# Four one-hot products of a gate block become two of twice the size, in a mixer-and-retrieval step on one Trainium2 core

## The chip, the cores and the metric

The kernel runs on one core of a Trainium2 chip. The metric is device time in microseconds from the start to the end of one execution; the time of the kernel before is the median of three. Engine names as in the profile: PE is TensorE, PEld its weight load, DVE is VectorE, ACT is ScalarE, POOL is GpSimd, SP is SyncE.

## What is computed

One layer of a decoder trunk over 592 tokens (16 meta and 512 prompt tokens, 8 samples of 8), width 1024: norm, one input projection into a short-convolution branch and a chunked state-space branch, their merge, an output projection, and then a product-key retrieval over 16384 single-neuron experts. The change lies in the retrieval:

```python
s = jnp.einsum('thik,hink->thin', q, sub_keys)           # 8 heads, two halves, 128 keys each
s_top, i_top = lax.top_k(s, 16)
cand = s_top[:, :, 0, :, None] + s_top[:, :, 1, None, :]
best_s, best_c = lax.top_k(cand.reshape(..., 256), 16)
i1, i2 = ...                                             # the two key numbers of each pick
eid = i1 * 128 + i2
g = jax.nn.softmax(best_s, axis=-1)
act = jax.nn.gelu(jnp.einsum('thkd,td->thk', u_tab[eid], tb))
out = jnp.einsum('thk,thkd->td', g * act, v_tab[eid])
```

## The kernel before

160 of the 576 kept tokens (NS) are served by gathering their experts' rows. The other 416 (ND) are served densely: for each of 128 first keys, PE multiplies a unit of 128 experts by all 416 tokens (`activations(m)`, m counting the units), ACT applies gelu, and later the products are gated and multiplied by the second table. For the dense part a gate matrix of 128 by 128 is needed per token: entry (i1, i2) is the pick's softmax weight, and it is built as a product of two one-hot matrices on PE.

This happens in 26 blocks (NB) of 16 tokens (TB). The picks lie on the 128 partitions (one pick each), so for one block DVE writes, in two buffers by turns (`par`), three planes of 16 tokens by 128 keys in 16-bit floats: the one-hot of one key (`oh_a`), the one-hot of the other key times the first part of its weight, and the same times the second part of the weight (`oh_w`; the weight is split in two 16-bit parts, in `partb`). Then PE does 32 small matmuls (`gates(b, ...)`, line 1050), ACT copies the result out (`gates_out`, L1490), and SP stores it to DRAM (L614). Between the gates of two blocks PE does one or two `activations` units, by turns: `UB` is [1, 2, 1, 2, ...] with two neighbours of 2 in the middle. One unit is 24 matmuls (L994).

On DVE the order is written out by hand: `one_hots(b + 1)` with the row products (`row_dot`, L2042) that are due in block b, one or two by turns (`DOTS_B`). One `row_dot` multiplies a gathered row in `ug` by the token's row in PSUM. `one_hots(b)` waits until the gates of block b - 2 are done (`s_gm`), since it reuses their buffer. PE waits for `s_oh` before the gates of a block.

POOL does, for each unit m, the low part of its weights (`w_lo`, L704, both inputs in SBUF, 128 by 1024 fp32). It waits until PE has used unit m - 2, whose buffer it writes, and PE waits for it (`s_w`) before unit m. Behind it on POOL's queue stand the gathers of rows that come after unit m (`gathers_after(m)`, indirect DMAs, L696). In the stretch of the gate blocks there is none, one or two of them behind a unit. By the program, two stand behind units 86, 89, 92, 95, 98, 102, 106, 109, 112, 115 and 118, and none behind the unit that follows such a pair.

ACT's `picks_out` writes the keys and the weight's first part into `keyb` and `partb` from PSUM, and DVE's `parted_weights` writes the second part; each runs once per 128 tokens.

Of the kernel before, what the change touches and what calls it, by code (L numbers as in the profile page):

```python
# [5 lines left out]
ALU = mybir.AluOpType  # L6
ACT = mybir.ActivationFunctionType
# [4 lines left out]
F16 = mybir.dt.float16  # L12
U32 = mybir.dt.uint32

P = 128
D = 1024
# [30 lines left out]
ND = TK - NS  # L47
T_ROWS, T_HALF = TK - P, TK - P - HALF
TT = [(T_ROWS, PH)] + [(t, PH) for t in range(0, T_HALF, P)] + [(T_HALF, PH // 2)]
assert T_HALF % P == 0 and T_HALF <= ND  # L50
TB = 16
TW_ = TB // 2
NB = ND // TB
# [31 lines left out]
PART = float(2 ** 15)  # L85
# [121 lines left out]
def trunk(nc, xT, x_rows, units, keys, cols, heads, hist_a, hist_s, ssm_in, rows_u, rows_v,  # L207
# [6 lines left out]
    with ExitStack() as ctx:  # L214
        def at(name, off, shape, dt=F32):
            n = 2 if dt in (BF16, F16) else 4
            for s in shape[1:]:
                n *= s
            assert base + off + n <= end, (name, off + n, end - base)
            return nc.alloc_sbuf_tensor_at(name, shape, dt, offset=base + off)  # L220
# [22 lines left out]
        ident = const("ident", [P, P])  # L243
# [19 lines left out]
        R_XS = R_RING + (RAW + 4) * 4 * D  # L263
# [95 lines left out]
        pick = tk("pick", [P, 3, PH * TOPK])  # L359

        R_UG = R1 + 2 * 4 * NKEYS * SB
# [9 lines left out]
        assert lpos[0] <= R_HT  # L371

        mid, mpos = stack(R_MA)
        keyb = mid("keyb", [P, 2, ND], F16)
        partb = at("partb", R_UG + 5 * 4 * D, [P, 2, ND], F16)
        assert R_UG + 5 * 4 * D + 4 * ND <= R_X
        wrest = mid("wrest", [P, ND])
        iota2 = at("iota2", A_CAUSAL, [P, P, 2], F16)
# [9 lines left out]
        stacked = (fold if SPREAD == 4 else fold2)[:]  # L388
        e_hi = [e_hi0[:], e_hi1[:], w_hi[:, 1, :], w_hi[:, 0, :]]

        oh_a = at("oh_a", R_XS, [P, 2, TW_, P, 2], F16)
        oh_w = at("oh_w", R_XS + 4 * TB * P, [P, 2, 2, TW_, P, 2], F16)
        gt = at("gt", R1, [P, 2, NKEYS, SB])

        p_hi = [at("p_hi0", R1, [P, GI, ND], F32R), at("p_hi1", R_HT, [P, GI, ND], F32R)]
# [7 lines left out]
        ps = ctx.enter_context(nc.psum_tensor("ps", [P, 8, 512], F32))  # L403
# [6 lines left out]
        S3, S0, S1, S2 = (ps[:, 4 + i, :] for i in range(4))  # L410
# [102 lines left out]
        s_eq = sem("one_hots_compared")  # L513
        s_oh = sem("one_hots_ready")
# [198 lines left out]
        def _(pe):  # L713
            mm = pe.matmul
# [104 lines left out]
            for n in range(N_RAW, U_PARK + 1):  # L819
                if n > N_RAW:  # L820
                    tile(n, n, h_hi, h_lo)
                c = n - U_XBC - TURN0
# [4 lines left out]
                if 0 <= c < NC:  # L827
                    t0, w = CHUNKS[c]
                    last = pe.transpose(S0[0:w, 0:P], dq[:, t0:t0 + w], ident[:])
                    if c == NC - 1:  # L830
                        last = mm(S0[w:2 * w, 0:P], dq[:, t0:t0 + w], ident[:], start=True, stop=True)
                    last.then_inc(s_dT, 1)
                elif c == NC:
                    mm(S0[:, 0:HEADS * NE], ones[0:HEADS, :], bde[:].rearrange("p h e -> p (h e)"),
                       start=True, stop=True).then_inc(s_dT, 1)
# [4 lines left out]
            for c, (t0, n) in enumerate(CHUNKS):  # L840
                sample = c == NC - 1
                for g in range(GROUPS):
# [5 lines left out]
                    if ys < 0:  # L848
# [5 lines left out]
                        for j in range(4):  # L854
                            last = pe.transpose(S3[0:n, j * P:(j + 1) * P], xs[:, 4 * g + j, ch], ident[:])
# [23 lines left out]
                    for j in range(4):  # L879
                        last = pe.transpose(S3[0:n, j * P:(j + 1) * P], xs[:, 4 * g + j, ch], ident[:])  # L880
# [7 lines left out]
                    for h in range(HPG):  # L888
# [3 lines left out]
                        else:  # L892
                            p0 = h % 2 * HEADDIM
                            mm(S1[p0:p0 + HEADDIM, h // 2 * n:(h // 2 + 1) * n], xh, wT[0:n, h, 0:n],  # L894
                               start=True, stop=True)
                    if sample:
                        for hb in range(2):
                            k = 2 * g + hb
                            pe.wait_ge(s_pl[k % 3], 16 * (k // 3 + 1))
                        cmf = cm[:].rearrange("p b r -> p (b r)")  # L900
                        for j, b in enumerate(STORED):
                            last = mm(S2[j % 2 * n:(j % 2 + 1) * n, :], cmf[:, b * TS:(b + 1) * TS],  # L902
                                      prev[:, (2 * g + j // 4) % 3, j % 4, :],
                                      start=j < 2, stop=j >= DEC_B - 2)
                    else:
                        for j in range(4):
                            last = mm(S2[:, j * n:(j + 1) * n], state[:, g, j * P:(j + 1) * P], Cg,  # L907
                                      start=True, stop=True)
# [4 lines left out]
                    if sample:  # L913
                        pe.wait_ge(s_ysb, g + 1)
                        for j in range(4):
                            last = mm(S0[:, j * n:(j + 1) * n], ysb[:, j * P:(j + 1) * P], fold2[:],
                                      start=True, stop=True)
                        last.then_inc(s_yT, 1)

                        for q_ in range(4):  # L920
# [4 lines left out]
                            for a in range(2):  # L925
                                half = slice(a * n // 2, (a + 1) * n // 2)
                                last = mm(pair_banks[q_ % 2][:, a, :], bTm[half, 4 * a + q_, :], xde[half, :],
                                          start=True, stop=True)
# [19 lines left out]
            for g in range(1, GROUPS):  # L948
                n = U_AO + 2 * g
# [68 lines left out]
            def picks(j):  # L1018

                pe.wait_ge(s_scs, min(j + 2, len(TT)))  # L1020
                pe.wait_ge(s_pk, j + 1)
                parts = [slice(0, P)] if TT[j][1] == PH else [slice(0, HALF), slice(HALF, P)]
                for i in range(3):
                    for p_ in parts:
                        n = p_.stop - p_.start
                        last = mm(S0[p_, i * P:i * P + n], pick[p_, i, 0:n], ident[p_, p_], start=True, stop=True)
                last.then_inc(s_pkT, 1)

            turn_rows(0, g_sum[:], h_rows)
# [13 lines left out]
            def gates(b, par, first):  # L1043
                pe.wait_ge(s_oh, b + 1)
                if not first:
                    pe.wait_ge(s_gt, b)
                for j in range(TB):
                    a, c = divmod(j, 2)
                    for i in range(2):
                        last = mm(ps[:, 4 + j // 4, j % 4 * P:(j % 4 + 1) * P], oh_a[:, par, a, :, c],  # L1050
                                  oh_w[:, par, i, a, :, c], start=i == 0, stop=i == 1)
                last.then_inc(s_gm, 1)

            for m in range(M_TOP, M_LEAD):
# [31 lines left out]
            for u in range(KT):  # L1086
                m = NKEYS + (NG - 1) * KT + u
                expert_unit(m, m % HS_, (L0 + m) // 2, (p_hi[1], p_lo[1]), 0)
                if u == 1:
# [4 lines left out]
                    for k in range(KT):  # L1094
                        last = mm(turned_spread[:, k], osb_x[:, k * P:(k + 1) * P], stacked, start=True, stop=True)
# [11 lines left out]
        def _(act):  # L1107
# [73 lines left out]
            for i in range(2):  # L1181
                a, b = slice(i * HEADS, (i + 1) * HEADS), slice(i * TS, (i + 1) * TS)
# [24 lines left out]
            for j in range(CT + 1):  # L1207
                if j < CT:
                    n = U_XBC + j
# [12 lines left out]
                if j == 0:  # L1222
                    act.wait_ge(s_sp, 1)
                    act.activation(dq[64:96, :], dq[0:32, :], ACT.Exp).then_inc(s_de, 1)
                    first, rest = to_end(0, T_END), to_end(T_END, T - T_END)
# [4 lines left out]
                if j:  # L1230
                    i = j - 1
# [6 lines left out]
                c = j - TURN0  # L1238
# [30 lines left out]
            for c, (t0, n) in enumerate(CHUNKS):  # L1269
                sample = c == NC - 1  # L1270
                for g in range(GROUPS):
# [9 lines left out]
                    if not sample:  # L1281
                        for i in range(2):
                            half = slice(i * HEADDIM, (i + 1) * HEADDIM)
                            spread_cum = ps[half, 6:8, :].rearrange("p a (h i q) -> p a h i q", h=2, i=2)[:, :, :, i, :]
                            last = act.activation(ysb[half, :].rearrange("p (a h q) -> p a h q", a=2, h=2),
                                                  spread_cum, ACT.Exp)
# [173 lines left out]
            def picks_out(j):  # L1460

                act.wait_ge(s_pkT, j)
                n = min(P, ND - TT[j][0])
                here = slice(TT[j][0], TT[j][0] + n)
                turned_picks = S0[:, 0:3 * P].rearrange("p (a t) -> p a t", a=3)[:, :, 0:n]
                act.activation(keyb[:, :, here], turned_picks[:, 0:2], ACT.Copy)
                act.activation(partb[:, 0, here], turned_picks[:, 2], ACT.Copy, scale=PART)
                act.activation(wrest[:, here], turned_picks[:, 2], ACT.Copy, scale=PART).then_inc(s_pks, 1)

            scores_out(0)  # L1470
            for j in range(len(TT)):
                m0, n = M_TILE[j], UT[j]
# [122 lines left out]
            for i in range(SPREAD):  # L1595
                a = slice(i * NX, (i + 1) * NX)
                last = act.activation(stacked[a, :], ident[a, a], ACT.Copy)
# [17 lines left out]
        def _(dve):  # L1615
            chain = [0]

            def link(ins):
                chain[0] += 1
                ins.then_inc(s_dc, 1)  # L1620
                dve.wait_ge(s_dc, chain[0])

            tt_, ts_, stt = dve.tensor_tensor, dve.tensor_scalar, dve.scalar_tensor_tensor
# [54 lines left out]
            v, i, w = (root0[:, k, :] for k in range(3))  # L1678
# [3 lines left out]
            n = T // P  # L1682
# [103 lines left out]
            for c, (t0, n) in enumerate(CHUNKS):  # L1786
                sample = c == NC - 1
                mask = smask[:].rearrange("p b r -> p (b r)") if sample else causal[0:n, 0:n]
                for g in range(GROUPS):
# [40 lines left out]
                    if sample:  # L1830
# [5 lines left out]
                        for hb in range(2):  # L1836
                            k = 2 * g + hb
# [201 lines left out]
            def row_dot(k):  # L2039

                rows = row_landed(k)
                dve.tensor_tensor_reduce(rows, rows, h_rows if k < N_PICK else h_spread, 1.0, 0.0, ALU.mult, ALU.add, dots[:, k:k + 1])\  # L2042
                    .then_inc(s_ud, 1)
# [11 lines left out]
            def one_hots(b, par, due=()):  # L2055
                if b >= 2:
                    dve.wait_ge(s_gm, b - 1)
                t0 = b * TB
                shape = [P, TW_, P, 2]
                across = iota2[:].unsqueeze(1).to_broadcast(shape)  # L2060
                key_a, key_b, *weight = (a.rearrange("p (a c) -> p a c", c=2).unsqueeze(2).to_broadcast(shape)
                                         for a in [keyb[:, i, t0:t0 + TB] for i in range(2)] +
                                         [partb[:, i, t0:t0 + TB] for i in range(2)])
                plain = oh_w[:, par, 1]
                tt_(plain, across, key_b, ALU.is_equal).then_inc(s_eq, 1)  # L2065
                tt_(oh_a[:, par], across, key_a, ALU.is_equal)  # L2066
                for k in due[0:1]:
                    row_dot(k)
                dve.wait_ge(s_eq, b + 1)
                tt_(oh_w[:, par, 0], plain, weight[0], ALU.mult)  # L2070
                for k in due[1:2]:
                    row_dot(k)
                tt_(plain, plain, weight[1], ALU.mult).then_inc(s_oh, 1)  # L2073
                for k in due[2:]:
                    row_dot(k)

            def parted_weights(j):

                dve.wait_ge(s_pks, j)
                here = slice(TT[j][0], min(TT[j][0] + P, ND))  # L2080
                rest = wrest[:, here]
                link(tt_(partb[:, 1, here], rest, partb[:, 0, here], ALU.subtract))

            for j, (t0, heads) in enumerate(TT):
                rows, np_ = 2 * heads, heads * TOPK
# [265 lines left out]
```

## Time and profile before

| | |
|---|---|
| three executions | 2277.97, 2279.46, 2281.86 us; median 2279.46 |
| span of the profiled execution | 2278.5 us; its own time is not listed apart |
| PE busy | 2236.1 us, 98% |
| DVE busy | 1585.6 us, 70% |
| POOL busy | 1435.2 us, 63% |
| gate blocks on PE | from 1391.7 to 1617.2 us |

The profiled span stands 1.0 us below the median of the three times, so a difference of the span is read as a difference of the time. Times of the trace are microseconds from the start of the span. A busy share is an average over the whole span; the stretch of the gate blocks is a tenth of it, and there the shares are others.

### The profile page before, as it was taken

Reading aid. Unit: us, or ns where it says so; the run is one execution under the profiler, and the core shown is the slowest. Engines: PE = TensorE matmul, PEld = TensorE weight load, DVE = VectorE, ACT = ScalarE, POOL = GpSimd, SP = SyncE. Lnnn points to the kernel's source line nnn. Section 1 sums busy time; section 2 is a strip of 40 time slices with the busy share of each in tenths; the row PEclk is TensorE's granted clock in tenths of the full one; section 3 lists DMA queues with packets and bytes.
Section 4 is the critical chain, followed back from the end, with each engine's and each line's share of the span. In section 5 each row is a group of like instructions: output and inputs, shape, how many; then the busy total and the mean of one; then the engine's idle time right before and its main releaser. Section 6 shows DMA issues by size and latency. Waiting matters only on the chain.

```text
span 2278.5 us, 38285 instructions
## 1 busy us (share of the span) xinstructions
PE 2236.1 (98%) x14510; PEld 2157.4 (95%) x14510; DVE 1585.6 (70%) x2792; ACT 811.5 (36%) x1194; POOL 1435.2 (63%) x851
## 2 busy tenths in 40 slices
PE   9999999999999999999999999999989999999998
PEld 9999999997799999999999998999989999999998
DVE  7866444546578426237998899999568777777874
ACT  4443223432132002124434334444444444444442
POOL 5554343432354555546878785777778888888873
PEclk9999999999999999999999999999999999999999
DMA  5223222225663232335989886999999999999982
GB/s 215 89 75 140 97 93 97 97 96 184 246 239 128 81 125 79 101 97 197 333 299 311 309 312 229 325 323 340 358 374 390 374 372 372 378 375 376 379 311 79
DMA packets 212800, 535.19 MB, mean 235 GB/s; under 512 B 16816, under 2 KB 101168, under 8 KB 210224
## 3 DMA queue, kind: packets, MB, share of 16 engines
q1 hardware_dynamic: 111392, 234.65, 30.9%
q0 software_dynamic: 46080, 167.79, 19.4%
q10 hardware_dynamic: 55184, 130.77, 15.6%
q8 instruction: 97, 1.59, 0.3%
q14 instruction: 47, 0.39, 0.0%
HBM read 453.89 MB, written 79.25 MB: 234 GB/s over the span
## 4 chain that ended last, share of the span: by engine, by line
PE 72%; DVE 20%; DMA 4%; issue 1%; POOL 1%; ACT 1%; ACTq 0%; DVEq 0%; SPq 0%; POOLq 0%
PE ps L994 36%; PE ps L730 29%; DVE ug L2042 3%; DVE oh_w L2070 2%; DVE oh_a L2066 2%; DVE oh_w L2073 2%; DVE oh_w L2065 2%; DMA cxb<-parked_tiles 1%; DMA gbuf<-gate_scratch 1%; POOL w_lo L704 1%; DVE prev L1841 1%; PE ps L1007 1%; PE ps L907 1%; PE ps L894 1%; PE ps L902 1%
## 5 line engine op out<-in xcount | busy, mean ns | idle before, releaser
L673 POOL TENSOR_SCALAR w_hi<-raw 128x1024 fp32r<-128x1024 f32 x129 | 138.1, 1071 | 518.7 <-issue 388.6
L704 POOL TENSOR_TENSOR w_lo<-raw,e_hi 128x1024 fp32r<-128x1024 f32 x128 | 314.7, 2459 | 124.9 <-PE ps L994 116.7
L704 POOL TENSOR_TENSOR w_lo<-raw,w_hi 128x1024 fp32r<-128x1024 f32 x128 | 316.6, 2473 | 98.6 <-PE ps L994 97.3
L994 PE MATMUL ps<-p_hi,w_lo 128*128 128x416 f32 x1024 | 361.5, 353 | 0.0
L994 PE MATMUL ps<-g_hi,w_lo 128*128 128x416 f32 x1024 | 359.2, 351 | 0.0
L675 POOL TENSOR_TENSOR w_lo<-raw,w_hi 128x1024 fp32r<-128x1024 f32 x129 | 319.8, 2479 | 10.8
L730 PE MATMUL ps<-h_hi,w_hi 128*128 128x288 f32 (+2 forms) x1216 | 274.3, 307 | 1.5 <-ACT ma L1326 1.5
L730 PE MATMUL ps<-h_lo,w_hi 128*128 128x288 f32 (+2 forms) x1216 | 262.9, 298 | 0.0
L730 PE MATMUL ps<-h_hi,w_lo 128*128 128x288 f32 (+2 forms) x1216 | 262.3, 297 | 0.0
L2042 DVE CUSTOM_DVE_ANT_0 ug<-ug,ps 128x1024 f32<-128x1024 f32 x160 | 192.5, 1212 | 56.3 <-DMA ug<-rows_u,eid 45.5
L2051 DVE SCALAR_TENSOR_TENSOR ps<-ug,coef,ps 128x1024 f32<-128x1024 f32 x158 | 203.6, 1289 | 30.4 <-DVE x L2194 25.0
L730 PEld LDWEIGHTS ps<-h_hi,w_hi 128*128 128x128 f32 x1216 | 196.7, 189 | 27.1 <-issue 24.6
L696 POOL DMA_INDIRECT ug<-rows_u,eid x160 | 191.3, 1196 | 35.6 <-issue 22.1
L1420 ACT ACTIVATE e_hi<-raw 128x1024 fp32r<-128x1024 f32 x128 | 135.8, 1061 | 207.1 <-DMA raw<-units 171.3
L730 PEld LDWEIGHTS ps<-h_lo,w_hi 128*128 128x128 f32 x1216 | 197.0, 189 | 0.0
L730 PEld LDWEIGHTS ps<-h_hi,w_lo 128*128 128x128 f32 x1216 | 196.9, 189 | 0.0
L994 PEld LDWEIGHTS ps<-p_hi,w_lo 128*128 128x128 f32 x1024 | 192.9, 188 | 1.9
L1420 ACT ACTIVATE w_hi<-raw 128x1024 fp32r<-128x1024 f32 x128 | 135.9, 1062 | 164.7 <-PE ps L994 90.0
L994 PEld LDWEIGHTS ps<-g_hi,w_lo 128*128 128x128 f32 x1024 | 192.9, 188 | 1.7
L994 PE MATMUL ps<-p_hi,w_hi 128*128 128x416 f32 x512 | 181.2, 354 | 4.1 <-DVEq L2196 4.1
L994 PE MATMUL ps<-g_hi,e_hi 128*128 128x416 f32 x512 | 182.0, 355 | 2.7 <-POOL w_lo L704 2.7
L994 PE MATMUL ps<-g_hi,w_hi 128*128 128x416 f32 x512 | 182.2, 356 | 2.1 <-ACT abuf L1441 1.3
(357 smaller groups left out, 5093.6 us busy)
## 6 DMA issues: line engine op xcount, KB each, us to landing
raw<-units SPq DMA_DIRECT2D x385, 512.0 KB, 4.7
gate_scratch<-gt SPq DMA_DIRECT2D x52, 512.0 KB, 7.3
activation_scratch<-ge ACTq DMA_DIRECT2D x120, 208.0 KB, 5.4
abuf<-activation_scratch ACTq DMA_DIRECT2D x30, 832.0 KB, 8.8
gbuf<-gate_scratch ACTq DMA_DIRECT2D x30, 832.0 KB, 12.2
prev<-ssm_in ACTq DMA_DIRECT2D x8, 1024.0 KB, 6.5
ssm_s<-prev ACTq DMA_DIRECT2D x8, 1024.0 KB, 4.2
cxb<-parked_tiles ACTq DMA_DIRECT2D x8, 870.0 KB, 6.9
```

Source lines behind the costliest of these rows:

```text
L673: pool.tensor_scalar(w_hi[:, s, :], raw[:, r, :], 1.0, 1.0, ALU.mult, ALU.mult).then_inc(s_whi, 1)
L675: pool.tensor_tensor(w_lo[:, s, :], raw[:, r, :], w_hi[:, s, :].bitcast(F32), ALU.subtract)\
L696: pool.indirect_dma_start(out=ug[SLOT[j]][:], out_offset=None, in_=table, in_offset=bass.IndirectOffsetOnAxis(ap=eid[:, k:k + 1], axis=0)) ...
L704: pool.tensor_tensor(w_lo[:, n % 2, :], raw[:, n % RAW, :], e_hi[m % HS_].bitcast(F32), ALU.subtract)\
L730: last = mm(a[:, h, :], w, m[:, k0 + k, t0 + h * w_:t0 + (h + 1) * w_], start=start and k == 0 and i == 0, stop=stop and k == KT - 1 and i ...
L994: last = mm(accp[par], w[:, k * P:(k + 1) * P], x_[:, k, t0:t0 + ND], start=k == 0 and i == 0, stop=k == KT - 1 and i == 2)
L1420: act.activation(e_hi[m % HS_], raw[:, n % RAW, :], ACT.Copy).then_inc(s_ehi, 1)
L2042: dve.tensor_tensor_reduce(rows, rows, h_rows if k < N_PICK else h_spread, 1.0, 0.0, ALU.mult, ALU.add, dots[:, k:k + 1])\
L2051: stt(a, rows, coef[:, k:k + 1], a, ALU.mult, ALU.add).then_inc(s_ud, 1)
L2065: tt_(plain, across, key_b, ALU.is_equal).then_inc(s_eq, 1)
L2066: tt_(oh_a[:, par], across, key_a, ALU.is_equal)
L2070: tt_(oh_w[:, par, 0], plain, weight[0], ALU.mult)
```

## The change

The three planes of a block become one tile `oh`: plane 0 and plane 1 are the weighted one-hots, plane 2 the one-hot of the other key. One comparison writes planes 1 and 2 together, and one multiplication writes planes 0 and 1 together, reading plane 1 for both. For that the two keys are laid out side by side in each block (and stand in the other order, so PE's turned picks are written to `(1, 0, 2)[i]`), and so are the two weight parts. The first `row_dot` stands after the comparison, and all others after the multiplication, which signals `s_oh`; before, the second stood ahead of the last multiplication.

```diff
-        keyb = mid("keyb", [P, 2, ND], F16)
-        partb = at("partb", R_UG + 5 * 4 * D, [P, 2, ND], F16)
+        keyb = mid("keyb", [P, NB, 2, TB], F16)
+        partb = at("partb", R_UG + 5 * 4 * D, [P, NB, 2, TB], F16)
-        oh_a = at("oh_a", R_XS, [P, 2, TW_, P, 2], F16)
-        oh_w = at("oh_w", R_XS + 4 * TB * P, [P, 2, 2, TW_, P, 2], F16)
+        oh = at("oh", R_XS, [P, 2, 3, TW_, P, 2], F16)
...
-                        last = mm(S0[p_, i * P:i * P + n], pick[p_, i, 0:n], ident[p_, p_], start=True, stop=True)
+                        to = (1, 0, 2)[i] * P
+                        last = mm(S0[p_, to:to + n], pick[p_, i, 0:n], ident[p_, p_], start=True, stop=True)
...
-                        last = mm(ps[:, 4 + j // 4, j % 4 * P:(j % 4 + 1) * P], oh_a[:, par, a, :, c],
-                                  oh_w[:, par, i, a, :, c], start=i == 0, stop=i == 1)
+                        last = mm(ps[:, 4 + j // 4, j % 4 * P:(j % 4 + 1) * P], oh[:, par, 2, a, :, c],
+                                  oh[:, par, i, a, :, c], start=i == 0, stop=i == 1)
...
-                act.activation(keyb[:, :, here], turned_picks[:, 0:2], ACT.Copy)
-                act.activation(partb[:, 0, here], turned_picks[:, 2], ACT.Copy, scale=PART)
+                act.activation(keyb[:, blocks].rearrange("p b i t -> p i b t"),
+                               turned_picks[:, 0:2].rearrange("p i (b t) -> p i b t", t=TB), ACT.Copy)
+                act.activation(partb[:, blocks, 0], turned_picks[:, 2].rearrange("p (b t) -> p b t", t=TB),
+                               ACT.Copy, scale=PART)
...
-                plain = oh_w[:, par, 1]
-                tt_(plain, across, key_b, ALU.is_equal).then_inc(s_eq, 1)
-                tt_(oh_a[:, par], across, key_a, ALU.is_equal)
+                shape = [P, 2, TW_, P, 2]
+                across = iota2[:].unsqueeze(1).to_broadcast([P, 2 * TW_, P, 2])
+                keys_ = keyb[:, b].rearrange("p i (a c) -> p (i a) c", c=2).unsqueeze(2)\
+                    .to_broadcast([P, 2 * TW_, P, 2])
+                weights = partb[:, b].rearrange("p i (a c) -> p i a c", c=2).unsqueeze(3).to_broadcast(shape)
+                plain = oh[:, par, 1].unsqueeze(1).to_broadcast(shape)
+                tt_(oh[:, par, 1:3].rearrange("p i a k c -> p (i a) k c"), across, keys_, ALU.is_equal).then_inc(s_eq, 1)
                 for k in due[0:1]:
                     row_dot(k)
                 dve.wait_ge(s_eq, b + 1)
-                tt_(oh_w[:, par, 0], plain, weight[0], ALU.mult)
-                for k in due[1:2]:
-                    row_dot(k)
-                tt_(plain, plain, weight[1], ALU.mult).then_inc(s_oh, 1)
-                for k in due[2:]:
+                tt_(oh[:, par, 0:2], plain, weights, ALU.mult).then_inc(s_oh, 1)
+                for k in due[1:]:
                     row_dot(k)
```

`parted_weights` is the same subtraction of 128 (at the end 32) columns, in the new layout.

## Rows read from the trace of the kernel before

**Rows 1.** The page: span, and the chain that ended last, by engine.
```profile
span 2278.5 us, 38285 instructions
PE 72%; DVE 20%; DMA 4%; issue 1%; POOL 1%; ACT 1%; ACTq 0%; DVEq 0%; SPq 0%; POOLq 0%
```

**Rows 2.** PE by stretch: from:to, us, PE busy (instructions), granted clock, DMA share, GB/s.
```profile
1386.00:1391.70 5.70, 0.17 (x7) 0.88 0.96 347
1391.70:1580.00 188.30, 188.30 (x1454) 0.99 0.90 300
1580.00:1617.20 37.20, 36.37 (x294) 1.00 1.03 335
1660.00:1700.00 40.00, 33.45 (x159) 0.91 0.99 374
```

**Rows 3.** Groups of instructions on DVE, 1384 to 1620 us: busy us, mean ns.
```profile
L2070 DVE TENSOR_TENSOR oh_w<-oh_w,partb 128x2048 f16<-128x2048 f16 x26 | 59.0, 2269 | 0.0
L2066 DVE TENSOR_TENSOR oh_a<-iota,keyb 128x2048 f16<-128x2048 f16 x26 | 53.6, 2061 | 0.0
L2042 DVE CUSTOM_DVE_ANT_0 ug<-ug,ps 128x1024 f32<-128x1024 f32 x38 | 45.8, 1207 | 0.0
L2073 DVE TENSOR_TENSOR oh_w<-oh_w,partb 128x2048 f16<-128x2048 f16 x26 | 43.1, 1658 | 0.0
L2065 DVE TENSOR_TENSOR oh_w<-iota,keyb 128x2048 f16<-128x2048 f16 x26 | 38.2, 1468 | 0.1
```

**Rows 4.** The same product in two lengths, DVE's groups, 1100 to 1400 us.
```profile
L2140 DVE TENSOR_TENSOR eq<-eq,topf 128x2048 bf16<-128x2048 bf16 x3 | 3.7, 1226 | 0.1
L2140 DVE TENSOR_TENSOR eq<-eq,topf 128x1024 bf16<-128x1024 bf16 x1 | 0.7, 693 | 0.0
```

**Rows 5.** POOL in order of time, one period of gate blocks: start, us, what.
```profile
1459.56 3.25 POOL L704 TENSOR_TENSOR w_lo<-raw,w_hi 128x1024 fp32r<-128x1024 f32 x1 [3.51 <-PE ps L994]
1462.96 1.77 POOL L696 DMA_INDIRECT ug<-rows_u,eid  x1 [0.15 <-issue]
1464.74 2.39 POOL L704 TENSOR_TENSOR w_lo<-raw,e_hi 128x1024 fp32r<-128x1024 f32 x1
1467.29 1.77 POOL L696 DMA_INDIRECT ug<-rows_u,eid  x1 [0.16 <-issue]
1469.36 1.95 POOL L696 DMA_INDIRECT ug<-rows_u,eid  x1 [0.30 <-issue]
1471.34 2.41 POOL L704 TENSOR_TENSOR w_lo<-raw,e_hi 128x1024 fp32r<-128x1024 f32 x1
```

**Rows 6.** DVE in order of time, the same period.
```profile
1464.95 3.27 DVE L2073 TENSOR_TENSOR oh_w<-oh_w,partb 128x2048 f16<-128x2048 f16 x1
1468.15 1.22 DVE L2065 TENSOR_TENSOR oh_w<-iota,keyb 128x2048 f16<-128x2048 f16 x1
1469.29 1.21 DVE L2066 TENSOR_TENSOR oh_a<-iota,keyb 128x2048 f16<-128x2048 f16 x1
1470.42 1.21 DVE L2042 CUSTOM_DVE_ANT_0 ug<-ug,ps 128x1024 f32<-128x1024 f32 x1
```

**Rows 7.** PE's gate matmuls in order of time, three blocks.
```profile
1463.77 2.01 PE L1050 MATMUL ps<-oh_w,oh_a 128*128 128x128 f16 x32
1470.20 2.01 PE L1050 MATMUL ps<-oh_w,oh_a 128*128 128x128 f16 x32
1481.17 2.01 PE L1050 MATMUL ps<-oh_w,oh_a 128*128 128x128 f16 x32
```

**Rows 8.** Gathers in two stretches, 1400 to 1604 and 1604 to 1700 us: min/median/max ns.
```profile
L696 POOL DMA_INDIRECT ug<-rows_u,eid x32: 1643/1766/1958, 1414.4 to 1603.0; - x32
L696 POOL DMA_INDIRECT ug<-rows_u,eid x28: 933/954/1958, 1603.0 to 1699.6; - x28
```

**Rows 9.** The first block, DVE and POOL in order of time.
```profile
1384.74 1.23 DVE L2065 TENSOR_TENSOR oh_w<-iota,keyb 128x2048 f16<-128x2048 f16 x1
1385.78 2.38 POOL L704 TENSOR_TENSOR w_lo<-raw,e_hi 128x1024 fp32r<-128x1024 f32 x1
1385.89 3.36 DVE L2066 TENSOR_TENSOR oh_a<-iota,keyb 128x2048 f16<-128x2048 f16 x1
```

More of the change, by code:

```diff
@@ L1464, in picks_out @@
                 here = slice(TT[j][0], TT[j][0] + n)
+                blocks = slice(TT[j][0] // TB, (TT[j][0] + n) // TB)
                 turned_picks = S0[:, 0:3 * P].rearrange("p (a t) -> p a t", a=3)[:, :, 0:n]
-                act.activation(keyb[:, :, here], turned_picks[:, 0:2], ACT.Copy)
-                act.activation(partb[:, 0, here], turned_picks[:, 2], ACT.Copy, scale=PART)
+                act.activation(keyb[:, blocks].rearrange("p b i t -> p i b t"),
+                               turned_picks[:, 0:2].rearrange("p i (b t) -> p i b t", t=TB), ACT.Copy)
+                act.activation(partb[:, blocks, 0], turned_picks[:, 2].rearrange("p (b t) -> p b t", t=TB),
+                               ACT.Copy, scale=PART)
                 act.activation(wrest[:, here], turned_picks[:, 2], ACT.Copy, scale=PART).then_inc(s_pks, 1)
@@ L2057, in one_hots @@
                     dve.wait_ge(s_gm, b - 1)
[L2058 to L2063, printed above, removed]
-                plain = oh_w[:, par, 1]
-                tt_(plain, across, key_b, ALU.is_equal).then_inc(s_eq, 1)
-                tt_(oh_a[:, par], across, key_a, ALU.is_equal)
+                shape = [P, 2, TW_, P, 2]
[5 more added lines that the diff above has]
+                tt_(oh[:, par, 1:3].rearrange("p i a k c -> p (i a) k c"), across, keys_, ALU.is_equal).then_inc(s_eq, 1)
                 for k in due[0:1]:
@@ L2080, in parted_weights @@
                 here = slice(TT[j][0], min(TT[j][0] + P, ND))
-                rest = wrest[:, here]
-                link(tt_(partb[:, 1, here], rest, partb[:, 0, here], ALU.subtract))
+                blocks = slice(here.start // TB, here.stop // TB)
+                rest = wrest[:, here].rearrange("p (b t) -> p b t", t=TB)
+                link(tt_(partb[:, blocks, 1], rest, partb[:, blocks, 0], ALU.subtract))
             for j, (t0, heads) in enumerate(TT):
```

## The prediction, made before the changed kernel was run

> **What bounds the kernel now.** I read the page first: the chain that ended last gives DVE 20% of the span [rows 1], and in order of time it runs on DVE without a break from 1382 to 1604 us, the stretch of the gate blocks. That reads as if DVE were the bound there. PE's busy time by stretch says otherwise: from 1391.7 to 1580 us PE is busy for all of 188.3 us, and from 1580 to 1617.2 us it lacks 37.20 - 36.37 = 0.83 us [rows 2]. Both engines are full at once. The chain follows DVE because the last block's product ended just when PE wanted it and DVE had not paused before. The only large hole of PE is ahead of the first block: 5.70 - 0.17 = 5.53 us [rows 2]. So a faster DVE can win at most 5.53 + 0.83 = 6.4 us in this stretch, and a hindrance to PE costs in full.
>
> The next view was the groups on DVE. A product of 2048 elements has the same form in all four lines, yet their means lie between 1468 and 2269 ns [rows 3]. The order of time tells why. In line 2073's product of 1464.95 us, 3.27 us long, POOL's w_lo ran from 1464.74 to 1467.13 us; the product did its work only behind it, and ended 1.1 us after it [rows 5, 6]. Undisturbed products start 1.14 us apart [rows 6]. In the other direction POOL's w_lo took 2.39 us undisturbed and 3.25 us when it started at 1459.56 us [rows 5]. A product and w_lo shut each other out. All four groups together are busy for 59.0 + 53.6 + 43.1 + 38.2 = 193.9 us; 104 products of 1.21 us would be 125.8 us, so 68 us are such waits [rows 3]. A row product (line 2042) has one input in PSUM and shows none: mean 1207 ns [rows 3].
>
> Last the gathers. Here they take 1.77 us, afterwards 0.95 us [rows 8]. The one of 1467.29 us ended at 1469.06, 0.85 us after the product that had been let go at 1467.13 ended its work (1468.2); the one of 1469.36 us found a product started 0.07 us earlier, and ended at 1471.31, again 0.88 us after that product's end at 1470.4 [rows 5, 6]. So a gather that finds a product at work waits for its end and then needs 0.85 us.
>
> **What PE asks of POOL.** From gates to gates two blocks on is 1481.17 - 1463.77 = 17.40 us, three units and two gates [rows 7]. Gates take some 1.85 us (2.01 us with overlap), a unit (17.40 - 3.70) / 3 = 4.57 us. In the shown period the tight w_lo is the one behind two gathers: it ended at 1471.34 + 2.41 = 1473.75 us [rows 5]. Its unit is the last before the gates of 1481.17, and starts at 1481.17 - 4.57 = 1476.60 us [rows 7]. The spare time is 2.85 us.
>
> **The change, part by part.**
>
> Fixed costs of DVE. A product of 1024 16-bit elements took 693 ns and one of 2048 took 1226 ns, 533 ns per 1024 [rows 4]; so 4096 elements take 1226 + 1066 = 2.29 us, and 2.2 us from start to start. Two of them save 4 x 1.14 - 2 x 2.21 = 0.14 us a block, 3.6 us of DVE over 26 blocks; the bounds are nothing (2 x 1.14) and twice that. I price it at nothing on PE, because PE is full. What carries over of the rate: innermost there are two neighbours and beyond them a repeated key, as before, and the new outer repetition of plane 1 is over 2048 elements in a row. If the multiplication lost the rate, it would do 1024 elements in 1.14 us, as the row product does from fp32 [rows 3], so 4.5 us in place of 2.3: a rival.
>
> DVE's waits. Each w_lo stops the next product behind it. If a row product fills part of that time, DVE loses 2.39 - 1.14 = 1.25 us, otherwise up to 2.39. Before, one or two of a block's four starts of products had a row product ahead; now it is one or both of two. So DVE loses less: of 39 w_lo perhaps 15 change from 2.39 to 1.25, 17 us of DVE. Again it is DVE's, not PE's. DVE then comes to stand at its wait for the gates of block b - 2.
>
> POOL's waits, the cost. Each operation on POOL that finds a product at work now waits up to 2.2 us, not 1.14. I walk the shown period with the new products, PE's times as they were, DVE at its own wait. The w_lo of 1459.5 finds a row product and runs to 1461.9; the multiplication waits for it and runs to 1464.1. The gather behind w_lo waits for the multiplication, and ends at 1464.1 + 0.85 = 1464.95 (before 1464.73). w_lo runs to 1467.36. The comparison, held by it, runs to 1469.5; the first gather of the pair ends at 1470.4 (before 1469.06). A row product runs to 1470.66 and the multiplication starts. The second gather stands ready at 1470.7, 0.3 us after the first, so it comes just too late, as all of its kind do now (1.95 us); it ends at 1472.87 + 0.85 = 1473.7 (before 1471.31). By then the next comparison has started at 1472.87; it needs the gates of 1470.20, which are done. It runs to 1475.07, and only then w_lo runs, to 1477.5. PE wanted it at 1476.6: it stands still for 0.9 us. The next period, walked the same way from there, gives 0.8 us, since PE's delay gives POOL that much back. So 0.85 us per pair of gathers.
>
> By the program there are 10 pairs before the end of the stretch in which the walk holds. Two, behind units 98 and 102, lie where the turns of one and two units break, and have less before them; I count 8 pairs: 8 x 0.85 = 6.8 us. DVE's 0.83 us at the end goes, as it has lead now: -0.8. Sum +6.0 us. The bounds: below nothing, if the second gather slips in ahead of the multiplication (then the walk ends at 1475.2 us and PE loses nothing); above, all 10 pairs and another 1.3 us each from the wait of the middle w_lo: 10 x 2.2 = 22 us.
>
> A rule that speaks against this step. By the Trainium skill, "SBUF — State Buffer", section "Who interferes with whom", a tensor_tensor with both inputs in SBUF takes only the shared read interface, and a GpSimd-issued DMA's descriptors need the write interface (it calls this inferred), so a gather would not wait for a product. The gathers' 1.77 against 0.95 us speaks against it here [rows 8]. By that rule the three gathers' waits would go and the sum would be -0.8 us.
>
> The first block. Before: comparison from 1384.74, POOL's w_lo ready at 1385.78, the second comparison held until 1388.2, then two multiplications, end about 1391.5 [rows 9]. Now: comparison to 1386.95, w_lo behind it to 1389.3, multiplication to 1391.5. No gain; if w_lo came before or after both, up to 2.2 us.
>
> Moved and rewritten: the second row product goes behind the multiplication, so s_oh comes 1.14 us earlier in such blocks, and its row's slot comes free 1.14 us later at most, against gathers that look back seven or nine rows: nothing. PE's 32 matmuls and ACT's copies have the same number and form of elements: nothing. parted_weights runs five times on 128 columns or fewer: nothing, at worst 0.1 us each. No DMA is added. Behind w_lo on POOL stand the gathers; SP's next load of a unit waits for w_lo and slips with it. After the stretch PE lacks 40.00 - 33.45 = 6.55 us at 1660 to 1700 us with the DMA engines full [rows 2]; if the load is spread by the longer stretch, some of it comes back. I take none, bound 6.5 us.
>
> **Rivals.**
>
> Nothing measurable, 2278.7 us (2276.5 to 2284). The spare 2.85 us holds: DVE at its wait for gates leaves gaps, or the second gather slips in. For it: 2.85 us is more than two extra waits of 1.07 us; against: three gathers and a w_lo lie in the row. The skill's rule gives this time too.
>
> Faster, 2273 us. DVE really was the bound, and its 20 us of freed time let PE close the holes at the start and the end: 2279.5 - 6.4. It decides from the point where the first block no longer meets a w_lo, and the downstream hole shrinks too. Against: PE is full for 188.3 us.
>
> Slower by DVE and POOL in turn, 2295 to 2303 us. Per period, four products of 2.2, three w_lo of 2.39 and three row products of 1.14 us are 19.4 us if nothing overlaps, against 17.4: 12 periods give 24 us, less DVE's lead. It decides from the point where fewer than two of the three row products lie under a w_lo. With a lost rate of the multiplication, 26 x 2.2 = 57 us and more: 2336 us.
>
> **How the numbers follow.** A measurement here tells about 0.2% (4.6 us) from no change. The profiled span stands 1.0 us under the median; I add the sum to the median: 2279.5 + 6.0 = 2285.5 us. Chances: POOL late by +2 to +11 us 0.45; nothing measurable 0.28; faster 0.12; DVE and POOL in turn 0.12; rate lost 0.03. The likeliest case's own range is 2281.5 to 2290.5 us; the range over the cases, 2275 to 2295 us. Of the first case three parts in four are slower by over 0.2%, the rest within: slower 0.34 + 0.12 + 0.03 = 0.49, same 0.39, faster 0.12.
>
> **What the profile after would show.** Two groups of 26 products, undisturbed at 2.29 us, against four of 1.21. Gathers in the stretch with a median near 2.8 us. POOL's total wait for PE in the stretch down, and w_lo as the releaser of PE's L994 in holes of about 0.85 us behind pairs of gathers. DVE idle before comparisons, on the gates. It would be wrong if gathers stay at 1.77 us, if PE stays full, or if products of 4096 elements come at 4 us and more.

## The result, and the profile after

Over 20 executions each, the changed kernel took 2284.74 us in the median (2277.17 to 2294.76) and the kernel before 2279.55 us (2272.02 to 2286.62). The ratio is 1.0025, with a 95% interval of 1.0013 to 1.0036, so it is slower by 3.0 to 8.2 us: +5.7 us by the ratio, +5.2 us between the medians. A second set (12 against 29 executions) gave 1.0038 (1.0023 to 1.0053). I had forecast 2285.5 us, +6.0.

Single executions scatter by 17.6 us in the changed kernel and by 14.6 us in the one before. The profiled one of the changed kernel was the slowest of its 20 (2294.76 us, span 2293.0). So its 14.5 us over the span before [rows 1] are not the effect; its stretches have to be compared one by one.

The page, chain by engine. POOL has come in with 3%, DVE has gone from 20 to 12% [rows 1]:

```profile
span 2293.0 us, 38233 instructions
PE 78%; DVE 12%; DMA 3%; POOL 3%; issue 2%; ACT 1%; ACTq 0%; DVEq 0%; SPq 0%; POOLq 0%
```

PE by stretch (columns as in [rows 2]): the hole ahead of the first block, the gate blocks, and two stretches behind them.

```profile
1387.50:1393.10 5.60, 0.22 (x9) 0.91 0.97 327
1393.10:1623.00 229.90, 226.18 (x1745) 0.99 0.91 297
1652.00:1660.00 8.00, 3.96 (x12) 0.68 0.91 346
1685.00:1700.00 15.00, 7.44 (x34) 0.86 1.03 408
```

The gate blocks end at 1623.0 us. From the start of the first gate matmul to that of the last it is now 229.8 us, before 225.2; PE lacks 3.7 us in it, before 0.83 [rows 2]. What it waits for, in the stretch from 1400 to 1604 us (who waited for whom: total us, times, longest):

```profile
POOL w_lo L703 <- PE ps L993: 25.3, 8, 11.7
PEld ps L993 <- POOL w_lo L703: 6.1, 7, 2.2
PE ps L993 <- POOL w_lo L703: 3.7, 7, 1.8
```

Seven times PE waits for w_lo. The second line and the third are one wait each time, seen at the weight load and at the matmul, and are not added. Since the ends of matmuls are modelled, I take the cost of a wait from the starts of the gates below. POOL, which had waited 58.6 us for PE there, waits 25.3. Its groups and DVE's, 1380 to 1640 us:

```profile
L695 POOL DMA_INDIRECT ug<-rows_u,eid x38 | 82.9, 2182 | 7.6 <-issue 3.6 <-DVE dots L2045 2.9
L2067 DVE TENSOR_TENSOR oh<-iota,keyb 128x4096 f16<-128x4096 f16 x26 | 81.1, 3118 | 30.5 <-PE ps L1050 30.4
L2071 DVE TENSOR_TENSOR oh<-oh,partb 128x4096 f16<-128x4096 f16 x26 | 76.3, 2933 | 0.0
L703 POOL TENSOR_TENSOR w_lo<-raw,e_hi 128x1024 fp32r<-128x1024 f32 x22 | 70.1, 3186 | 24.1 <-PE ps L993 23.8
```

The products of 4096 elements are busy for 81.1 + 76.3 = 157.4 us, those before for 193.9 [rows 3], and DVE now idles 30.4 us on the gates. DVE became faster, and the kernel did not.

One period on POOL, in order of time, against [rows 5]:

```profile
1466.53 0.96 POOL L695 DMA_INDIRECT ug<-rows_u,eid  x1
1467.51 2.38 POOL L703 TENSOR_TENSOR w_lo<-raw,e_hi 128x1024 fp32r<-128x1024 f32 x1
1470.06 2.83 POOL L695 DMA_INDIRECT ug<-rows_u,eid  x1 [0.16 <-issue]
1473.19 3.02 POOL L695 DMA_INDIRECT ug<-rows_u,eid  x1 [0.30 <-DVE dots L2045]
1476.23 3.64 POOL L703 TENSOR_TENSOR w_lo<-raw,e_hi 128x1024 fp32r<-128x1024 f32 x1
```

and DVE in the same period, against [rows 6]:

```profile
1468.71 3.34 DVE L2067 TENSOR_TENSOR oh<-iota,keyb 128x4096 f16<-128x4096 f16 x1 [3.44 <-PE ps L1050]
1471.98 1.21 DVE L2045 CUSTOM_DVE_ANT_0 ug<-ug,ps 128x1024 f32<-128x1024 f32 x1
1473.12 2.28 DVE L2071 TENSOR_TENSOR oh<-oh,partb 128x4096 f16<-128x4096 f16 x1
1475.32 2.28 DVE L2067 TENSOR_TENSOR oh<-iota,keyb 128x4096 f16<-128x4096 f16 x1
```

Side by side, the two read as follows. The comparison (L2067) of 1468.71 us does its work only behind w_lo, which ends at 1469.9. The first gather waits for the comparison and ends 0.85 us behind it (1472.0 to 1472.9). The second starts 0.07 us after the multiplication, and takes 3.02 us where it had taken 1.95 [rows 5]. Then w_lo meets the next comparison and ends at 1479.87. PE's rows show what that costs: gates, the late unit with its wait, gates.

```profile
1473.09 2.01 PE L1050 MATMUL ps<-oh 128*128 128x128 f16 x32
1479.93 0.45 PE L993 MATMUL ps<-g_hi,e_hi 128*128 128x416 f32 x1 [0.24 <-POOL w_lo L703]
1484.56 2.01 PE L1050 MATMUL ps<-oh 128*128 128x128 f16 x32
1554.72 2.01 PE L1050 MATMUL ps<-oh 128*128 128x128 f16 x32
1563.13 0.45 PE L993 MATMUL ps<-g_hi,w_hi 128*128 128x416 f32 x1 [1.83 <-POOL w_lo L703]
1567.76 2.01 PE L1050 MATMUL ps<-oh 128*128 128x128 f16 x32
```

From the first of these gates to the next is 11.47 us, before 1481.17 - 1470.20 = 10.97 [rows 7]: 0.50 us. At the pair behind unit 106 it is 13.04 us: 2.07 us. All seven, from the same kind of rows: 0.79 + 0.50 + 0.50 + 0.53 + 2.07 + 0.48 + 0.61 = 5.5 us. DVE had cost 1.1 us near the end before: two gate intervals of 6.95 and 7.04 us are now 6.42 and 6.43. That leaves 4.4 us; the stretch grew by 229.8 - 225.2 = 4.6 us, and the rest is in its first interval (below).

### The profile page after: what moved, and what is told of

Its sections match the earlier page's. It is cut to its first block, busy times and chain, and to the rows that moved or that the text cites. A ratio compares the mean times of both kernels' runs of the same rounds, so it can differ in the third digit from the quotient of the medians.

```text
span 2293.0 us, 38233 instructions
## 1 busy us (share of the span) xinstructions
PE 2243.3 (98%) x14510; PEld 2162.9 (94%) x14510; DVE 1548.5 (68%) x2740; ACT 811.2 (35%) x1194; POOL 1474.9 (64%) x851
## 4 chain that ended last, share of the span: by engine, by line
PE 78%; DVE 12%; DMA 3%; POOL 3%; issue 2%; ACT 1%; ACTq 0%; DVEq 0%; SPq 0%; POOLq 0%
PE ps L993 40%; PE ps L729 30%; POOL w_lo L703 2%; DVE oh L2067 1%; PE ps L1050 1%; DVE ug L2045 1%; DMA gbuf<-gate_scratch 1%; POOL ug L695 1%; DVE prev L1844 1%; PE ps L1006 1%; PE ps L906 1%; PE ps L893 1%; DMA cxb<-parked_tiles 1%; PE ps L901 1%; PE ps L926 1%
## 5 line engine op out<-in xcount | busy, mean ns | idle before, releaser
L703 POOL TENSOR_TENSOR w_lo<-raw,e_hi 128x1024 fp32r<-128x1024 f32 x128 | 327.1, 2556 | 110.7 <-PE ps L993 99.0
L703 POOL TENSOR_TENSOR w_lo<-raw,w_hi 128x1024 fp32r<-128x1024 f32 x128 | 324.2, 2533 | 84.8 <-PE ps L993 83.5
L674 POOL TENSOR_TENSOR w_lo<-raw,w_hi 128x1024 fp32r<-128x1024 f32 x129 | 319.7, 2478 | 10.8
L695 POOL DMA_INDIRECT ug<-rows_u,eid x160 | 210.3, 1314 | 37.7 <-issue 21.8
```

Source lines behind the costliest of these rows:

```text
L674: pool.tensor_tensor(w_lo[:, s, :], raw[:, r, :], w_hi[:, s, :].bitcast(F32), ALU.subtract)\
L695: pool.indirect_dma_start(out=ug[SLOT[j]][:], out_offset=None, in_=table, in_offset=bass.IndirectOffsetOnAxis(ap=eid[:, k:k + 1], axis=0)) ...
L703: pool.tensor_tensor(w_lo[:, n % 2, :], raw[:, n % RAW, :], e_hi[m % HS_].bitcast(F32), ALU.subtract)\
```

## The experiments

The ratio is always to the kernel before on the same chip, with its 95% interval. "The stretch" is the time from the first to the last gate matmul in the profile, "the handover" the time from there to the first matmul of the second table. Where a version adds lines to the program, its later lines carry higher numbers.

**Layout alone (e1_layout).** The four products in the old order, in the new layout.

```diff
-                tt_(oh[:, par, 1:3].rearrange(...), across, keys_, ALU.is_equal).then_inc(s_eq, 1)
...
+                tt_(oh[:, par, 1], across, key_b, ALU.is_equal).then_inc(s_eq, 1)
+                tt_(oh[:, par, 2], across, key_a, ALU.is_equal)
...
-                tt_(oh[:, par, 0:2], plain, weights, ALU.mult).then_inc(s_oh, 1)
-                for k in due[1:]:
...
+                tt_(oh[:, par, 0], oh[:, par, 1], weight[0], ALU.mult)
+                for k in due[1:2]:
+                    row_dot(k)
+                tt_(oh[:, par, 1], oh[:, par, 1], weight[1], ALU.mult).then_inc(s_oh, 1)
+                for k in due[2:]:
```

Expected: 

> The new layout of keys, weight parts and planes, with four products of 2048 elements in the old order. Theory (POOL's operations wait for a product at work, and 4096 elements make that wait 1.1 us longer): no long product is left, so gathers in the stretch of the gate blocks come back to a median of 1.77 us, PE has no hole on w_lo there, and the time is that of the kernel before, 0 +- 2 us. Rival (the new layout itself costs, by the addresses of the planes or by ACT's copies into the blocks): the time stays 4 to 6 us above the kernel before, with gathers at 1.77 us.

Measured: 1.0007 (0.9994 to 1.0020); stretch 224.0 us, no wait of PE on w_lo. Gathers, 1400 to 1600 us (min/median/max ns):

```profile
L695 POOL DMA_INDIRECT ug<-rows_u,eid x30: 1641/1768/1952, 1414.6 to 1596.5; - x30
```

The layout costs nothing that is measured. The loss comes with the long products; the second row product, which the change moved too, stands at its old place here, and at its new one in e3_mul_double, at no cost either.

**One long product alone (e2_cmp_double, e3_mul_double).** The first keeps only the comparison at 4096 elements, by the second half of the diff above; the other keeps only the multiplication, by the first half, and with it the new place of the row product.

Expected: 

> The changed kernel with only the comparison kept at 4096 elements; the multiplication is two of 2048 with the second row product between them, as before the change. Theory: the second gather of a pair no longer falls behind a long multiplication (3.02 us back to 1.95 us), so w_lo behind the pair comes some 1.1 us earlier and the PE holes on w_lo (0.85 us per pair) are gone or under 0.2 us; time 0 to +2 us against the kernel before. Rival (any long product costs alike, or POOL and DVE by turns): half of the loss or more stays, +3 us.

Expected: 

> The changed kernel with only the multiplication kept at 4096 elements; the comparison is two of 2048. Theory: the gather behind the unit's w_lo and the second one of the pair still meet the long multiplication, but w_lo behind the pair is held by a comparison of 2048 only: the PE hole of 0.85 us shrinks by up to 1.1 us, so it is near nothing; 0 to +3 us against the kernel before. Rival (the loss is proportional to how many long products there are): +2.5 to +3 us in this one and in the one with the long comparison alike.

Measured: 0.9993 (0.9981 to 1.0005) and 0.9992 (0.9979 to 1.0004); stretches 223.0 and 223.3 us; PE never waits for w_lo. The gathers, comparison kept long and then multiplication kept long:

```profile
L695 POOL DMA_INDIRECT ug<-rows_u,eid x30: 1762/1772/2855, 1416.6 to 1599.2; - x30
```

```profile
L695 POOL DMA_INDIRECT ug<-rows_u,eid x32: 934/1767/2842, 1408.2 to 1596.6; - x32
```

The loss is not proportional to the number of long products: one kind costs nothing, both together go beyond the spare time. But neither version makes the row behind a pair much longer. With the long comparison only 2 of the 30 gathers take over 2.8 us, and the two of a pair mostly 1.77 and 1.88. With the long multiplication 9 of 32 do, single ones in the period that I read, and the pair there takes 1.77 and 0.94 us: I had expected its second gather to meet the long multiplication still, and it did not. So these two runs do not measure what one longer wait costs by itself. Both versions have the 1.1 us of DVE's waits near the end back; that either is faster than the kernel before is not shown, since both intervals contain 1.

**The gathers of a pair apart, in the changed kernel (e4_spread_after).**

```diff
+            after = {m: list(gathers_after(m)) for m in range(2 * NKEYS)}
+            for m in range(M_LEAD, M_GATE):
+                if len(after[m]) == 2 and not after[m + 1]:
+                    after[m + 1] = [after[m].pop()]
...
-                for j in gathers_after(m):
+                for j in after[m]:
                     gather(j)
```

Expected: 

> The changed kernel, and in the stretch of the gate blocks the second gather of each pair stands behind the next unit's w_lo, behind which none stood; nothing else moves. Theory: w_lo behind the first gather starts some 3 us earlier, so it has more spare time than one long product can take; the PE holes on w_lo (9.8 us less what is not there before) fall to under 1 us in total, and the time comes to 0 to -1 us of the kernel before, that is 5 us under the changed kernel. Rival (the loss lies elsewhere: DVE, the layout, or the DMA load after the stretch): the holes go, the time stays at +4 to +6 us.

Measured: 1.0003 (0.9992 to 1.0014); stretch 223.5 us. The long products are all there and 28 of the 30 gathers still take 2.83 us or more:

```profile
L695 POOL DMA_INDIRECT ug<-rows_u,eid x30: 941/2834/2840, 1415.0 to 1597.0; - x30
```

but of PE's seven waits one of 0.3 us is left:

```profile
PE ps L998 <- POOL w_lo L708: 0.3, 1, 0.3
```

So neither DVE nor the number of long waits makes the longer stretch, but w_lo behind a pair being late. Moving POOL's work by one unit removes it, with DVE's program untouched.

**The same edit on the kernel before (e5_spread_before), and on the version with the long multiplication alone (e7_spread_mul_double).**

Expected: 

> The kernel before, with the second gather of each pair behind the next unit's w_lo. Theory: PE had no hole on w_lo there, so nothing is to be won: the same as before within 1.5 us. Rival (pairs of gathers delay something else too, so that moving them is a gain of its own, and says nothing on the change): 3 us or more faster.

Expected: 

> Two comparisons of 2048 and one multiplication of 4096, and the gathers apart: the combination that leaves POOL the most spare time and DVE some of its gain. Theory: PE is the bound, so 0 to -2 us against the kernel before, from the 0.8 us at the end of the stretch and the start. Rival (DVE's freed time counts): -4 us or more.

Measured: 1.0007 (0.9996 to 1.0017) and 1.0004 (0.9991 to 1.0017). Where there was no wait on w_lo, parting the pairs wins nothing that the time shows. And no combination tried is shown to beat the kernel before, whose PE was full but for 0.83 us.

**Half of the pairs apart (e8_spread_early, e9_spread_late).** As e4, with `m < 100` or `m > 100` added to the condition: the first parts the pairs behind units 86 to 98, the other those behind 102 to 118.

Expected: 

> The changed kernel with the second gather moved behind the next unit only for the five pairs behind units 86 to 98; those behind 106 to 118 stay pairs. Theory (each pair costs PE some 0.85 to 1 us on its own): about half of PE's waits on w_lo stay, all of them in the later half of the gate blocks; that stretch is 226 to 227.5 us long, between 223.5 and 230, and the time +1.5 to +4 us against the kernel before. Rival (POOL falls behind once and for all, so that the early pairs carry the loss): the early holes gone and the stretch as short as with all pairs apart.

Expected: 

> The same for the pairs behind units 106 to 118; those behind 86 to 98 stay. Theory: holes of PE on w_lo only in the earlier half, stretch 226 to 227.5 us, time +1.5 to +4 us. If the stretch behind the gate blocks, to the first matmul of the second table, is 52 us here and 55 or more with the early pairs apart, then the late pairs also cost there.

Measured: 1.0017 (1.0005 to 1.0029), stretch 225.7 us; and 1.0021 (1.0008 to 1.0033), stretch 226.3 us. Each has four waits left, all in the half whose pairs stayed. With the early pairs apart, three of the four (idle time in brackets):

```profile
1538.52 0.46 PE L998 MATMUL ps<-g_hi,e_hi 128*128 128x416 f32 x1 [0.25 <-POOL w_lo L708]
1556.45 0.46 PE L998 MATMUL ps<-g_hi,w_hi 128*128 128x416 f32 x1 [0.26 <-POOL w_lo L708]
1592.34 0.46 PE L998 MATMUL ps<-g_hi,e_hi 128*128 128x416 f32 x1 [0.32 <-POOL w_lo L708]
```

and with the late ones apart, two of the four:

```profile
1445.15 0.46 PE L998 MATMUL ps<-g_hi,w_hi 128*128 128x416 f32 x1 [0.53 <-POOL w_lo L708]
1498.92 0.46 PE L998 MATMUL ps<-g_hi,e_hi 128*128 128x416 f32 x1 [0.27 <-POOL w_lo L708]
```

So late pairs cost without the early ones, and POOL doesn't stay behind from early ones. Yet the pair behind unit 106, which was left in the first of the two, stops PE for 0.26 us there (1556.45) and not for 1.8, and the one behind 102 (1538.52), which cost nothing in the changed kernel, stops it for 0.25: what a pair costs is not its own, but depends on the pairs before it. Both stretches are shorter than half way would be (226.6 us), and 225.7 is under the 226 to 227.5 us that I expected; both times, +3.9 and +4.8 us, are more than the 0.7 and 1.3 us by which the stretch is longer than before explain, and the second is over my range of +1.5 to +4. Something outside the stretch may have a part. I had written that a handover of 52 us in e9 and of 55 or more in e8 would lay it to the late pairs; the profiles show 57.8 and 51.7 us, the other way round. The profile of e8 was of its fastest execution of 12, though, and that of e9 of its slowest.

**Further profiles of both kernels (a2_after_again, b2_before_again, a3_after_profile, b3_before_profile).**

Expected: 

> The changed kernel once more, for its time beside the others of this group and for a second profile. Theory: +5 to +6 us against the kernel before; the gate blocks again last 4 to 6 us longer from the first to the last gate matmul, with about 10 us of PE's waits on w_lo. What the first profile also showed, 6 us more between the last gates and the first matmul of the second table, is chance of one execution: here it is within 2 us of the kernel before. Rival (that stretch belongs to the change, by the load on the DMA engines): it is 6 us longer again, and the time +8 us or more.

Expected: 

> The kernel before once more, for a second profile. No hole of PE on w_lo in the stretch of the gate blocks, gathers at 1.77 us, first to last gate matmul 225 us within 1 us. If the stretch behind the gate blocks differs by several us from the first profile (52.4 us to the first matmul of the second table), it scatters by itself.

Expected: 

> A third profile of the changed kernel: gate blocks 229.5 to 230.5 us from first to last gate matmul, waits on w_lo 9 to 11 us. What follows up to the first matmul of the second table was 58.5 and 55.8 us: if it is the change's it stays at 55 us or more, if chance it comes near 52.

Expected: 

> A third profile of the kernel before: gate blocks 224.5 to 225.5 us, no wait of PE on w_lo; the stretch behind them was 52.4 and 51.0 us, and if it does not scatter it is under 53 us again.

Measured: the changed kernel 1.0038 (1.0023 to 1.0053); stretches 230.1 and 228.9 us; the kernel before 224.7 and 225.2 us. So the stretch is +4.6 us in the mean of three against three, and repeats within 1.2 us. Most of that scatter is in its first interval, from the first block's gates to the second's, in which the granted clock is low (0.59 to 0.89 in the six profiles, from 1391.7 to 1400 us): 8.9, 8.4 and 8.9 us before, 9.1, 7.7 and 8.2 us changed. Without it the stretch is 216.3 us in all three profiles before and 220.7, 222.4 and 220.7 us in the changed kernel, +5.0 us; by the same count e8 and e9 have +1.0 and +1.3 us. The second profile has a cost that the others have not. Its pair behind unit 106 keeps the gates 1565.77 - 1551.12 = 14.65 us apart, 3.68 more than 10.97, though PE's wait, 1.87 us, is hardly longer than in the first profile. PE's rows in time order, some left out:

```profile
1551.12 2.01 PE L1050 MATMUL ps<-oh 128*128 128x128 f16 x32
1559.57 0.46 PE L993 MATMUL ps<-g_hi,w_hi 128*128 128x416 f32 x1 [1.87 <-POOL w_lo L703]
1560.43 0.35 PE L993 MATMUL ps<-g_lo,w_hi 128*128 128x416 f32 x1
1561.48 0.55 PE L993 MATMUL ps<-g_hi,w_lo 128*128 128x416 f32 x1
1565.77 0.40 PE L1050 MATMUL ps<-oh 128*128 128x128 f16 x4
```

From 1560.8 to 1564.2 us the granted clock was 0.50 (1.2 GHz), and ten matmuls start 0.35 us apart there, not 0.19: 1.6 us. In the first and the third profile a wait of 1.83 and 1.82 us at the same place was followed by a granted clock of 1.00. Why it fell in one and not in the others, no run tells.

The first and the last matmul of the gates, third profile of each (min/median/max ns, first and last start):

```profile
L1050 PE MATMUL ps<-oh x832: 217/218/308, 1395.1 to 1624.0; 128*128 128x128 f16 x167
```

```profile
L1050 PE MATMUL ps<-oh_w,oh_a x832: 217/218/308, 1392.7 to 1617.9; 128*128 128x128 f16 x167
```

The handover, by kernel, with the time of the profiled execution:

| profile | handover, us | that execution, us |
|---|---|---|
| before (three) | 52.4, 51.0, 51.9 | first not listed; 2277.73; 2281.15 |
| e1, e2, e3 | 51.5, 52.0, 52.8 | 2278.36, 2280.30, 2274.71 |
| changed (three) | 58.5, 55.8, 57.9 | 2294.76, 2286.25, 2294.49 |
| e4, e5, e7 | 54.8, 56.5, 52.5 | 2282.27, 2285.25, 2278.89 |
| e8, e9 | 51.7, 57.8 | 2277.57, 2291.57 |

My expectation for the second profile, that this was chance and would fall within 2 us, was wrong: 55.8 and 57.9 us came, and the time of that set, +8.7 us, is the rival's (+8 us or more) and not my +5 to +6. The profile with 55.8 us is of an ordinary execution (2286.25 us, the median of its set is 2286.89). But it is not bound to the long products either. The kernel before with its gathers apart, whose time over 12 executions is unchanged, showed 56.5 us in an execution that was its slowest (2285.25). The profiled executions with a long handover are the ones with a long time, in whichever kernel. In the changed kernel's two slowest profiles a load of a unit (raw) comes late, with the DMA engines at 0.91 and 1.00 from 1652 to 1660 us, where PE waits. The waits for it, third profile of the changed kernel and of the one before, 1600 to 1700 us:

```profile
ACT e_hi L1420 <- DMA raw<-units: 17.1, 3, 11.0
PE ps L993 <- ACT abuf L1441: 4.5, 1, 4.5
```

```profile
ACT e_hi L1420 <- DMA raw<-units: 9.0, 3, 7.3
PE ps L994 <- ACT abuf L1441: 0.8, 1, 0.8
```

## Why the prediction came out as it did

**PE is the bound and DVE's gain counts for nothing: right.** DVE's products and their waits fell by 36.5 us (193.9 to 157.4) and DVE waits 30.4 us for the gates; e2, e3 and e7, which have one of the two long products without PE's waits, are the same as before within their intervals. The bound that I gave for the end, 0.83 us of PE's idle time, was a little small: by the starts of the gates it was 1.1 us.

**The price of a product: right.** I took 2.29 us busy for 4096 elements; undisturbed ones show 2.28, and their starts are 2.2 us apart. The rate was kept with the repeated plane. DVE's waits fell by more than the 17 us that I gave: 68 us before, 157.4 - 52 x 2.28 = 39 us now.

**POOL's operations wait for a product twice as long: right.** Gathers at 2.83 and 3.02 us (I had 2.8 and 3.0), and from the first gather of the pair on the walk's order of events is the one in the rows. Ahead of it the walk missed one: it had the single gather wait for the multiplication, and that gather takes 0.96 us in most periods. A gather that waits for nothing takes 0.95 us [rows 8]. By the Trainium skill, "SBUF — State Buffer", "Who interferes with whom", a tensor_tensor doesn't hold up a DMA whose descriptors GpSimd writes, as it takes only the read interface; the page calls the reason inferred. The trace does not agree with it: gathers at 2.83 us behind long products, and e1 brings 1.77 back by halving the products. What in the gather waits, its read or its write, no run here tells.

**0.85 us for each of 8 pairs: the term that was mis-sized.** By the starts of the gates it is 5.5, 7.2 and 5.5 us in the three profiles, not 6.8, and differently made up. In the first profile there are six waits that cost 0.48 to 0.79 us, and one of 2.07 us. Five of the small ones have a single gather before the pair that takes 0.96 us, since DVE stands at its own wait when it comes. At the pairs behind units 86 and 106 it takes three times as long:

```profile
1428.83 2.84 POOL L695 DMA_INDIRECT ug<-rows_u,eid  x1
1547.87 2.83 POOL L695 DMA_INDIRECT ug<-rows_u,eid  x1
```

These are the two that cost most, 0.79 and 2.07 us; why the second costs so much more, the rows of that gather don't say. I had taken every pair as one like the others. The pair behind unit 115, my eighth, stops PE not at all, and neither do those behind 98 and 102, which I had left out. In the second profile the pair behind 109 costs nothing and the one behind 106 costs 3.68 us, 1.6 of them by the clock, a term that the sum did not have. That the sum of +6.0 us came so near to +5.7 and lies below +8.7 is in part luck, as 6.8 us stood for eight equal waits, and as the handover below was put at nothing.

**The first block: right.** PE's hole is 5.4 us where it was 5.5. Here too the multiplication was held by w_lo, for 2 us.

**Nothing behind the stretch: not settled.** I took no change there and a bound of 6.5 us of gain. In three profiles of the changed kernel the handover was 4 to 7 us longer. Since long handovers also come in single executions of kernels whose median is unchanged, the profiles don't tell its mean. From the times: +5.7 and +8.7 us against 4.6 us of stretch leave 1 to 4 us for all that lies outside the stretch; in the first set the interval includes zero. The time up to the first gates takes part in the scatter as well: they start at 1391.7, 1390.9 and 1392.7 us before and at 1393.1, 1390.8 and 1395.1 us in the changed kernel. That the half-parted versions lost 4 to 5 us with 1 us of stretch points the same way, but no run shows that it is the handover. How a PE that comes some us later would make the unit's load later still, I can't say.

The rivals: that the spare 2.85 us would hold did not come in the changed kernel; PE kept its time with one long product only, or with the gathers apart. Faster did not come, and DVE and POOL by turns did not either, as DVE had 30.4 us left over.

## What to carry to other kernels

Ask of a longer instruction what it shuts out while it runs: here the engine that gained had nothing to do with its gain, and the one that had to wait for it fed PE. Compare the spare time of that engine's tightest result with the sum of the added waits in the row ahead of it, not with one of them. When such a row is the trouble, moving one piece of it by one place can take the loss away.

## What the runs showed that I had not expected

PE's clock takes part, in the gate blocks (the second profile, above) and in the handover. In the first profile of the changed kernel PE was busy for 3.96 of the 8 us from 1652 to 1660 us, and the granted clock was 0.68 in the mean (the lower of its two levels, 1.2 GHz, for part of that stretch), and 0.89 in the 8 us after it, in which PE was busy throughout. In the third profile of the kernel before it stayed at 1.00 from 1634 to 1670 us, but was 0.87 from 1670 to 1690 us, behind PE's holes there. So the hole in the handover also cost some slow matmuls behind it; that the changed kernel loses more by the clock in all is not shown.
